# A reordering of VectorE's and ScalarE's helper work in a hybrid encoder kernel: the norm of k between the Fourier sums, and one table sum ahead in each group of seven products

## The chip, the cores and the metric

The kernel runs on one core of one Trainium2 chip. The metric is the device time of one execution in microseconds (us). It is compared between kernels on the same chip.

## The reference

Two encoder layers over 512 positions of 1024 channels, in float32. Cut to its core:

```python
for l in range(DEPTH):                                     # DEPTH = 2
    xf, q, k, v, g_f, g_a = split(x @ w_in[l])
    y_f = real(fft2(xf by group of 128 channels)) @ w_branch_fourier[l]
    q = rope(rms_norm(q, q_norm_g[l])); k = rope(rms_norm(k, k_norm_g[l]))
    y_a = attention(q, k, v) @ w_branch_attn[l]            # 8 query heads, 2 key heads of 64
    mixed = sigmoid(g_f + b0) * y_f + sigmoid(g_a + b1) * y_a
    x = layer_norm(ALPHA * x + mixed @ w_out[l])
    # PEER: product keys choose 16 of 128*128 experts for each of 8 heads
    act = gelu(u[chosen] . x); y_p = sum(softmax(scores) * act * v[chosen])
    x = layer_norm(ALPHA * x + y_p)
```

## The kernel before

The program is written by hand, one in-order list of instructions for each engine, with counting semaphores between them (`x.at(l, n)` is the count that stands after n events in layer l). No scheduler moves anything: the order of the code is the order on the engine. float32 products are made of parts: each operand is split into a high part (`..._h`, `...h`) and a low rest (`..._l`, `...l`), and TensorE does three matmuls for one product (`product`, lines 1561 to 1563). The weights come as pieces of 128 x 2048 through SyncE's queue, and GpSimd splits them (lines 506, 518) where ScalarE doesn't take the high part.

The change touches two places.

**The attention preparation**, once a layer. TensorE has projected q, k, v and the Fourier input. ScalarE copies banks to SBUF; VectorE norms q (`norm_heads`: squares, sum, then `inv_root`, which needs ScalarE's square root, `root`, line 592), ropes it, and forms the low parts. TensorE then makes the position transform, four groups `g`, each with a cosine bank and a sine bank. ScalarE copies the sine bank (`sines`, line 638), and VectorE adds and subtracts the two into `yf` (lines 1114 to 1116), which counts `y_summed`. TensorE fills its time with gate products (`filler`): ten of them, then it waits for all four `y_summed` and both `q_low`, and transposes q in eight steps and, after eight more filler products, k in four (line 1741). Twelve filler products stand among the transposes in all. For k it waits for `k_low_done` (line 1125). Every gate product ends in a sigmoid on ScalarE (`fill_gates`, line 646). Sigmoid, square root and exponential each need their table loaded on ScalarE (ACT_TABLE_LOAD), plain copies need none.

**The groups of seven**, twelve in each layer. For all experts of a group, TensorE computes activations (`up`, four chunks c, two before and two behind the first four products of the group) and multiplies the weighed activations of the group by the table v. This second product is a 2 x 2 block product done with seven multiplications: P1, P2, P3, P5, then `up(1)`, then P4, P7, P6. Each is 12 matmuls (`seven_products`) into two banks, and the products use two pairs of banks in turn:

```python
pe.wait_ge(v_low.sem, v_low.at(l, 7 * k + (i + 1)))
pe.wait_ge(seven_added.sem, seven_added.at(l, 7 * k + (i - 1)))
```

The second line lets product i start only when the product two before it has been added from its banks. That is `add_seven` (line 1428) on VectorE. VectorE also makes the differences of table blocks (`table_sum`, line 1435: 1 and 2 before the gates, 3 and 4 later), multiplies the activations by the gates (`gate_cross`, lines 1374 to 1377; `gate_chunk`, line 1365), forms the sums of their blocks (`sums`, lines 1386 to 1390) and low parts (`raw_lows`, lines 1395 and 1398; `sum_lows`, line 1405). ScalarE makes the high part of a block (line 882), GpSimd its low part (line 552); P4's block waits for table sum 4, P7's for 2, P6's for 3, P5's for 1.

The eleven first groups of a layer have these parts. The last has `gate_chunk` in place of `gate_cross`, `end_lows` in place of `raw_lows`, and neither `sums` nor `sum_lows`.

Of the kernel before, what the change touches and what calls it, by code (L numbers as in the profile page):

```python
# [14 lines left out]
S, D, DEPTH = 512, 1024, 2  # L15
TB, KD = S // P, D // P
GROUPS = 4
HEADS, KV_HEADS, HD = 8, 2, 64
PAIRS = HEADS // KV_HEADS
NORMED = HEADS + KV_HEADS  # L20
# [98 lines left out]
def build(nc, x, stream, keys, ln0, ln1, ln2, qk_gain, gate_bias, consts, out):  # L119
    ctx = ExitStack()  # L120
    with ctx:
# [276 lines left out]
        def y_ready(layer, g):  # L398

            return (y_done.sem, y_done.at(layer, g + 1)) if g < GROUPS - 1 else (used.sem, used.at(layer, P_DFT + 1))  # L400
# [187 lines left out]
        def _(act):  # L588
            def root(count, cols):

                act.wait_ge(root_in.sem, count)
                nc.scalar.activation(rs[:, 1, cols], rs[:, 0, cols], ACT.Sqrt).then_inc(root_out.sem, 1)
# [12 lines left out]
            with act.Fori(0, DEPTH) as l:  # L605
# [20 lines left out]
                for g in range(GROUPS):  # L626
                    act.wait_ge(chan_done.sem, chan_done.at(l, g + 2))
                    nc.scalar.copy(Zh[:, g, :, :].rearrange("p a c -> p (a c)"), bank[CHAN_BANK[g + 1]][:]
                                   ).then_inc(chan_high.sem, 1)
                for g in range(GROUPS):  # L630
                    if g == GROUPS // 2:
                        act.wait_ge(q_roped.sem, q_roped.at(l, 1))
                        for h in range(2):
                            nc.scalar.copy(q_split[:, 2 * h:2 * h + 2, :, 0, :],
                                           qkv[:, 2 * h:2 * h + 2, 0:S].rearrange("p t (h d) -> p t h d", d=HD)
                                           ).then_inc(q_high.sem, 1)
                    act.wait_ge(*y_ready(l, g))
                    nc.scalar.copy(sines[:, g, :], bank[SIN_BANK[g]][:, 0:HALF]).then_inc(sines_copied.sem, 1)
                def fill_gates(u):
# [15 lines left out]
                act.wait_ge(y_summed.sem, y_summed.at(l, GROUPS))  # L655
                fill_gates(-2)
                for i in range(HEADS):
                    if i == HEADS // 2:
                        root(root_in.at(l, 2), slice(TB * HEADS, TB * NORMED))
                    stack_copy(i)  # L660
                act.wait_ge(k_roped.sem, k_roped.at(l, 1))
                nc.scalar.copy(k_split[:, :, :, 1, :],
# [306 lines left out]
        def _(dve):  # L969
# [54 lines left out]
            with dve.Fori(0, DEPTH) as l:  # L1024
# [78 lines left out]
                for g in range(GROUPS):  # L1103
                    if g == GROUPS // 2:
                        for h in range(2):
                            dve.wait_ge(q_high.sem, q_high.at(l, h + 1))
                            nc.vector.tensor_tensor(q_split[:, 2 * h:2 * h + 2, :, 1, :],
                                                    qkv[:, 2 * h:2 * h + 2, 0:S].rearrange("p t (h d) -> p t h d", d=HD),
                                                    q_split[:, 2 * h:2 * h + 2, :, 0, :].bitcast(F32),
                                                    ALU.subtract).then_inc(q_low.sem, 1)  # L1110
                    dve.wait_ge(*y_ready(l, g))
                    dve.wait_ge(sines_copied.sem, sines_copied.at(l, g + 1))
                    yc, ys = bank[COS_BANK[g]], sines[:, g, :]
                    nc.vector.tensor_tensor(yf[:, g, 0:HALF], yc[:, 0:HALF], ys[:, 0:HALF], ALU.subtract)
                    nc.vector.tensor_tensor(yf[:, g, HALF + 1:S], yc[:, 1:HALF], ys[:, 1:HALF], ALU.add)
                    nc.vector.tensor_copy(yf[:, g, HALF:HALF + 1], yc[:, HALF:HALF + 1]).then_inc(y_summed.sem, 1)
                gained(1)
                dve.wait_ge(kv_copied.sem, kv_copied.at(l, 2))
                norm_heads(HEADS, NORMED, TB * HEADS, k_turn, root_out.at(l, 2))
                rope_straight(HEADS, NORMED, TB * HEADS, 1, k_turn)  # L1120
                rope_crossed(HEADS, NORMED, 1, k_turn)
                rope_sum(HEADS, NORMED, k_turn, k_roped)
# [309 lines left out]
                def seven_group(k, par, last):  # L1432
# [13 lines left out]
                    if last:  # L1446
                        gate_chunk(k + 1, 0)
                    else:
                        gate_cross(k + 1, next_par, 0)
                    gate_chunk(k + 1, 1)  # L1450
                    dve.wait_ge(acc_zero.sem, acc_zero.at(l, 1))
                    add_seven(k, par, P1)
                    if not last:
                        sums(k + 1, next_par, 0)
                    add_seven(k, par, P2)
                    if last:
                        end_lows(0, 0)
                    else:
                        raw_lows(k + 1, next_par, 0)
                    add_seven(k, par, P3)  # L1460
                    dve.wait_ge(v_low.sem, v_low.at(l, 7 * k + (P3 + 1)))
                    dve.wait_ge(t_added.sem, t_added.at(l, 4 * k + 2))
                    table_sum(3, b22, b22, b11)
                    add_seven(k, par, P5)
                    dve.wait_ge(t_added.sem, t_added.at(l, 4 * k + 3))
                    table_sum(4, b21, b22, b21)
                    if not last:
                        sum_lows(k + 1, next_par, 0)
                    if last:
                        gate_chunk(k + 1, 2)  # L1470
                    else:
# [635 lines left out]
```

## Time and profile before

| | |
|---|---|
| time, median of 3 runs | 3717.09 us (3716.72 to 3717.18) |
| profiled execution, own time | 3716.72 us |
| its span | 3714.9 us |
| granted TensorE clock, mean | 0.998 |
| TensorE busy | 3669.6 us, 99% of the span |
| TensorE weight loads | 3031.1 us, 82% |
| VectorE busy | 2739.4 us, 74% |
| ScalarE busy | 1152.9 us, 31% |
| GpSimd busy | 2274.0 us, 61% |
| copy of the high part on GpSimd (L518), 316 times | 1319 ns in the mean |

A busy TensorE is one with a matmul under way. The matmuls overlap: one of 512 columns is shown with some 390 ns, and the next starts before it ends. In the timelines a line gives the start in us from the start of the span, the length, engine, line of the kernel, operation, what it writes and reads, and how many are merged into the row; in brackets the idle time of the engine ahead of it and what ended that. Two merged rows may overlap their neighbours a little.

### The profile page before, as it was taken

The page shows a single profiled execution, that of the slowest core. Times are in us where ns is not written, and L with a number is a line of the kernel's source. Part 1 is how long each engine was busy: PE and PEld are TensorE (multiplying, and loading weights), DVE is VectorE, ACT ScalarE, POOL GpSimd, SP SyncE. Part 2 cuts the span into 40 slices and gives each one's busy share as a digit, 9 for nine tenths or more (in the row PEclk, how much of TensorE's full clock was granted, in tenths as well). Part 3 has the DMA queues.
Part 4 walks back from the last instruction along what each step waited for, and adds up shares of the span by engine and source line. Part 5 has one row for each costly group of instructions (what it writes and reads, how often), then busy time and mean ns, then how long its engine had stood idle before and what let it go on. Part 6 is the DMA issues. An engine that isn't in the chain of part 4 may idle for free.

```text
span 3714.9 us, 53665 instructions
## 1 busy us (share of the span) xinstructions
PE 3669.6 (99%) x18336; PEld 3031.1 (82%) x18336; DVE 2739.4 (74%) x4377; ACT 1152.9 (31%) x1725; POOL 2274.0 (61%) x1028
## 2 busy tenths in 40 slices
PE   8999999999999999999999999999999999999998
PEld 7778888888888888888887788888888888888886
DVE  7545999994777577777675469989857775777776
ACT  1651134551111134444125412344411111444440
POOL 6445554336777676667764555543377776666765
PEclk9999999999999999999999999999999999999999
DMA  4122245887545433333221223368865553333332
GB/s 154 69 69 102 103 145 176 243 247 246 206 186 192 158 125 113 135 138 122 91 104 69 80 94 112 140 196 239 247 243 191 198 198 136 116 134 146 113 124 80
DMA packets 230086, 555.05 MB, mean 149 GB/s; under 512 B 10048, under 2 KB 141376, under 8 KB 181440
## 3 DMA queue, kind: packets, MB, share of 16 engines
q1 hardware_dynamic: 47968, 337.14, 25.6%
q10 hardware_dynamic: 181984, 216.17, 17.4%
q8 instruction: 78, 1.28, 0.1%
q14 instruction: 56, 0.46, 0.0%
HBM read 446.32 MB, written 106.95 MB: 149 GB/s over the span
## 4 chain that ended last, share of the span: by engine, by line
PE 94%; DVE 3%; POOL 2%; issue 1%; ACT 0%; DMA 0%; DVEq 0%; POOLq 0%; ACTq 0%
PE bank L1561 29%; PE bank L1562 29%; PE bank L1563 29%; PE bank L1890 2%; PE bank L1891 2%; POOL part_l L506 1%; PE bank L1687 1%; PE bank L1850 1%; PE bank L1675 1%; DVE X L998 1%; DVE X L1000 1%; POOL part_h L518 1%; PE bank L1666 0%; PE bank L1667 0%; DVE stats L984 0%
## 5 line engine op out<-in xcount | busy, mean ns | idle before, releaser
L506 POOL TENSOR_TENSOR part_l<-landing,part_h 128x1024 fp32r<-128x1024 f32 x536 | 1415.3, 2646 | 620.7 <-ACT part_h L751 455.0
L1561 PE MATMUL bank<-XTh,part_h 128*128 128x512 f32 (+1 forms) x2688 | 1047.5, 390 | 5.3 <-ACT Gf L646 2.9
L1563 PE MATMUL bank<-XTh,part_l 128*128 128x512 f32 (+1 forms) x2688 | 1034.0, 385 | 0.0
L1562 PE MATMUL bank<-XTl,part_h 128*128 128x512 f32 (+1 forms) x2688 | 1034.0, 385 | 0.0
L518 POOL TENSOR_SCALAR part_h<-landing 128x1024 fp32r<-128x1024 f32 x316 | 416.9, 1319 | 600.8 <-PE bank L1563 459.2
L1561 PEld LDWEIGHTS bank<-XTh,part_h 128*128 128x128 f32 x2688 | 505.2, 188 | 104.1 <-ACT Gf L646 3.8
L1563 PEld LDWEIGHTS bank<-XTh,part_l 128*128 128x128 f32 x2688 | 505.1, 188 | 101.4
L1562 PEld LDWEIGHTS bank<-XTl,part_h 128*128 128x128 f32 x2688 | 505.6, 188 | 95.8
L552 POOL TENSOR_TENSOR part_l<-vraw,part_h 128x1024 fp32r<-128x1024 f32 x168 | 443.1, 2655 | 179.8 <-ACT part_h L882 179.4
L1561 PE MATMUL bank<-part_h,Wh 128*128 128x512 f32 x1152 | 448.1, 389 | 0.0
L1562 PE MATMUL bank<-part_l,Wh 128*128 128x512 f32 x1152 | 448.1, 389 | 0.0
L1563 PE MATMUL bank<-part_h,Wl 128*128 128x512 f32 x1152 | 448.1, 389 | 0.0
L1322 DVE TENSOR_TENSOR bank<-acts_in,gate 128x512 f32<-128x512 f32 x144 | 302.1, 2144 | 66.8 <-DMA acts_in<-early_acts 59.4
L1343 DVE TENSOR_TENSOR X<-X,bank 128x512 f32<-128x512 f32 x288 | 184.1, 681 | 209.9 <-PE bank L1563 209.9
L831 ACT CAST Wh<-bank 128x512 fp32r<-128x512 f32 x144 | 84.4, 588 | 657.6 <-DVE bank L1322 648.7
L1563 PEld LDWEIGHTS bank<-part_h,Wl 128*128 128x128 f32 x1152 | 216.3, 188 | 45.0
L1562 PEld LDWEIGHTS bank<-part_l,Wh 128*128 128x128 f32 x1152 | 216.3, 188 | 45.0
L1561 PEld LDWEIGHTS bank<-part_h,Wh 128*128 128x128 f32 x1152 | 216.3, 188 | 44.6
L882 ACT CAST part_h<-vraw 128x1024 fp32r<-128x1024 f32 x168 | 171.1, 1046 | 193.8 <-DVE vraw L1435 143.9
L1435 DVE TENSOR_TENSOR vraw<-vraw,vraw 128x1024 f32<-128x1024 f32 x72 | 163.8, 2275 | 50.3 <-POOL part_l L552 50.3
L740 ACT ACTIVATE early<-bank 128x512 f32<-128x512 f32 x144 | 86.3, 599 | 367.8 <-PE bank L1563 327.2
L855 ACT ACTIVATE bank<-bank 128x512 f32<-128x512 f32 x112 | 65.2, 582 | 382.4 <-PE bank L1563 380.2
(214 smaller groups left out, 5908.5 us busy)
## 6 DMA issues: line engine op xcount, KB each, us to landing
landing<-stream SPq DMA_DIRECT2D x268, 1024.0 KB, 4.9
dense_gates<-spill ACTq DMA_DIRECT2D x32, 2048.0 KB, 9.3
gate<-dense_gates ACTq DMA_DIRECT2D x64, 1024.0 KB, 4.9
vraw<-stream SPq DMA_DIRECT2D x48, 1024.0 KB, 4.8
early_acts<-early ACTq DMA_DIRECT2D x144, 256.0 KB, 2.6
acts_in<-early_acts ACTq DMA_DIRECT2D x36, 1024.0 KB, 7.6
LNP<-ln ACTq DMA_DIRECT2D x4, 1024.0 KB, 5.7
X<-x SPq DMA_DIRECT2D x4, 512.0 KB, 7.5
```

The source lines that it names most:

```text
L506: nc.gpsimd.tensor_tensor(halves(part_l[s], h), halves(landing[s], h), halves(part_h[s], h).bitcast(F32), ALU.subtract).then_inc(split.sem, 1)
L518: nc.gpsimd.tensor_scalar(halves(part_h[s], h), halves(landing[s], h), 1.0, 0.0, ALU.mult, ALU.add).then_inc(high_part.sem, 1)
L552: nc.gpsimd.tensor_tensor(unit(part_l, i), block_of(*UNIT_BLOCK[i]), unit(part_h, i).bitcast(F32), ALU.subtract).then_inc(v_low.sem, 1)
L740: nc.scalar.activation(early[:, slot, :], bank[slot][:], ACT.Gelu).then_inc(early_out.sem, 1)
L831: nc.scalar.copy(Wh[:, par, c, :], bank[first_bank + c][:]).then_inc(w_high.sem, 1)
L882: nc.scalar.copy(unit(part_h, i), block_of(*UNIT_BLOCK[i])).then_inc(v_high.sem, 1)
L1322: nc.vector.tensor_tensor(w, acts_in[par][:, c, :], gate[par][:, :, c], ALU.mult).then_inc(w_full.sem, 1)
L1343: ins = nc.vector.tensor_tensor(xs, xs, new, ALU.add)
L1435: nc.vector.tensor_tensor(block_of(*out), block_of(*left), block_of(*right), ALU.subtract).then_inc(t_added.sem, 1)
L1561: nc.tensor.matmul(dst, sth, mvh, start=first, stop=False)
L1562: nc.tensor.matmul(dst, sth, mvl, start=False, stop=False)
L1563: return nc.tensor.matmul(dst, stl, mvh, start=False, stop=last)
```

## The change

Three moves. On ScalarE, the copies of `q_split` go ahead of all four `sines` copies, and the square root for k stands ahead of the third; before, it stood between the fourth and fifth copy of the transposed q. On VectorE, `gained(1)` (k's table with the gain in it) and `norm_heads` of k go ahead of the third `yf`. In a group of seven on VectorE, table sum 3 goes ahead of the second `gate_chunk`, `sums` ahead of P1's addition, `raw_lows` (in the last group `end_lows`) ahead of P2's, `sum_lows` ahead of P3's and table sum 4 ahead of P5's. No operation is added or dropped by the code.

```diff
--- before.py
+++ after.py
@@ -627,13 +627,14 @@
                     act.wait_ge(chan_done.sem, chan_done.at(l, g + 2))
                     nc.scalar.copy(Zh[:, g, :, :].rearrange("p a c -> p (a c)"), bank[CHAN_BANK[g + 1]][:]
                                    ).then_inc(chan_high.sem, 1)
+                act.wait_ge(q_roped.sem, q_roped.at(l, 1))
+                for h in range(2):
+                    nc.scalar.copy(q_split[:, 2 * h:2 * h + 2, :, 0, :],
+                                   qkv[:, 2 * h:2 * h + 2, 0:S].rearrange("p t (h d) -> p t h d", d=HD)
+                                   ).then_inc(q_high.sem, 1)
                 for g in range(GROUPS):
                     if g == GROUPS // 2:
-                        act.wait_ge(q_roped.sem, q_roped.at(l, 1))
-                        for h in range(2):
-                            nc.scalar.copy(q_split[:, 2 * h:2 * h + 2, :, 0, :],
-                                           qkv[:, 2 * h:2 * h + 2, 0:S].rearrange("p t (h d) -> p t h d", d=HD)
-                                           ).then_inc(q_high.sem, 1)
+                        root(root_in.at(l, 2), slice(TB * HEADS, TB * NORMED))
                     act.wait_ge(*y_ready(l, g))
                     nc.scalar.copy(sines[:, g, :], bank[SIN_BANK[g]][:, 0:HALF]).then_inc(sines_copied.sem, 1)
                 def fill_gates(u):
@@ -655,8 +656,6 @@
                 act.wait_ge(y_summed.sem, y_summed.at(l, GROUPS))
                 fill_gates(-2)
                 for i in range(HEADS):
-                    if i == HEADS // 2:
-                        root(root_in.at(l, 2), slice(TB * HEADS, TB * NORMED))
                     stack_copy(i)
                 act.wait_ge(k_roped.sem, k_roped.at(l, 1))
                 nc.scalar.copy(k_split[:, :, :, 1, :],
@@ -1108,15 +1107,15 @@
                                                     qkv[:, 2 * h:2 * h + 2, 0:S].rearrange("p t (h d) -> p t h d", d=HD),
                                                     q_split[:, 2 * h:2 * h + 2, :, 0, :].bitcast(F32),
                                                     ALU.subtract).then_inc(q_low.sem, 1)
+                        gained(1)
+                        dve.wait_ge(kv_copied.sem, kv_copied.at(l, 2))
+                        norm_heads(HEADS, NORMED, TB * HEADS, k_turn, root_out.at(l, 2))
                     dve.wait_ge(*y_ready(l, g))
                     dve.wait_ge(sines_copied.sem, sines_copied.at(l, g + 1))
                     yc, ys = bank[COS_BANK[g]], sines[:, g, :]
                     nc.vector.tensor_tensor(yf[:, g, 0:HALF], yc[:, 0:HALF], ys[:, 0:HALF], ALU.subtract)
                     nc.vector.tensor_tensor(yf[:, g, HALF + 1:S], yc[:, 1:HALF], ys[:, 1:HALF], ALU.add)
                     nc.vector.tensor_copy(yf[:, g, HALF:HALF + 1], yc[:, HALF:HALF + 1]).then_inc(y_summed.sem, 1)
-                gained(1)
-                dve.wait_ge(kv_copied.sem, kv_copied.at(l, 2))
-                norm_heads(HEADS, NORMED, TB * HEADS, k_turn, root_out.at(l, 2))
                 rope_straight(HEADS, NORMED, TB * HEADS, 1, k_turn)
                 rope_crossed(HEADS, NORMED, 1, k_turn)
                 rope_sum(HEADS, NORMED, k_turn, k_roped)
@@ -1447,25 +1446,25 @@
                         gate_chunk(k + 1, 0)
                     else:
                         gate_cross(k + 1, next_par, 0)
+                    dve.wait_ge(v_low.sem, v_low.at(l, 7 * k + (P3 + 1)))
+                    dve.wait_ge(t_added.sem, t_added.at(l, 4 * k + 2))
+                    table_sum(3, b22, b22, b11)
                     gate_chunk(k + 1, 1)
+                    if not last:
+                        sums(k + 1, next_par, 0)
                     dve.wait_ge(acc_zero.sem, acc_zero.at(l, 1))
                     add_seven(k, par, P1)
-                    if not last:
-                        sums(k + 1, next_par, 0)
-                    add_seven(k, par, P2)
                     if last:
                         end_lows(0, 0)
                     else:
                         raw_lows(k + 1, next_par, 0)
+                    add_seven(k, par, P2)
+                    if not last:
+                        sum_lows(k + 1, next_par, 0)
                     add_seven(k, par, P3)
-                    dve.wait_ge(v_low.sem, v_low.at(l, 7 * k + (P3 + 1)))
-                    dve.wait_ge(t_added.sem, t_added.at(l, 4 * k + 2))
-                    table_sum(3, b22, b22, b11)
-                    add_seven(k, par, P5)
                     dve.wait_ge(t_added.sem, t_added.at(l, 4 * k + 3))
                     table_sum(4, b21, b22, b21)
-                    if not last:
-                        sum_lows(k + 1, next_par, 0)
+                    add_seven(k, par, P5)
                     if last:
                         gate_chunk(k + 1, 2)
                     else:
```

VectorE in the first group of seven of the loop, before (rows of waits left out). `vraw` are the table's blocks, `sum_of` the sums of gated activations, `acc` and `X` what the products are added to, `bank` the accumulators:

```order
L1377 TENSOR_TENSOR sum_of_111<-bank,sum_of_111 128x256
...
L1365 TENSOR_TENSOR bank<-bank,gate_123 128x512
...
L1428 TENSOR_TENSOR acc_100<-acc_100,bank 128x512 x2
...
L1386 TENSOR_TENSOR sum_of_111<-sum_of_111,bank 128x256
...
L1388 TENSOR_TENSOR sum_of_111<-sum_of_111,bank 128x256
...
L1390 TENSOR_TENSOR sum_of_111<-bank,sum_of_111 128x256
...
L1428 TENSOR_TENSOR X<-X,bank 128x512 x2
L1395 TENSOR_TENSOR raw_l<-bank,raw_h 128x256
L1398 TENSOR_TENSOR raw_l<-bank,raw_h 128x2x256
...
L1428 TENSOR_TENSOR X<-X,bank 128x512 x2
...
L1435 TENSOR_TENSOR vraw_99<-vraw_99,vraw_98 128x2x512
```

The same place in the changed kernel (most line numbers are one lower):

```order
L1376 TENSOR_TENSOR sum_of_111<-bank,sum_of_111 128x256
...
L1434 TENSOR_TENSOR vraw_99<-vraw_99,vraw_98 128x2x512
...
L1364 TENSOR_TENSOR bank<-bank,gate_123 128x512
...
L1385 TENSOR_TENSOR sum_of_111<-sum_of_111,bank 128x256
...
L1387 TENSOR_TENSOR sum_of_111<-sum_of_111,bank 128x256
...
L1389 TENSOR_TENSOR sum_of_111<-bank,sum_of_111 128x256
...
L1427 TENSOR_TENSOR acc_100<-acc_100,bank 128x512 x2
L1394 TENSOR_TENSOR raw_l<-bank,raw_h 128x256
L1397 TENSOR_TENSOR raw_l<-bank,raw_h 128x2x256
...
L1427 TENSOR_TENSOR X<-X,bank 128x512 x2
```

The addition into `acc_100` is P1's, the next into `X` is P2's. The table sum and the three operations of `sums` now stand in front of P1's addition.

VectorE in the attention preparation of the changed kernel, from the low parts of q on. Before, the second to eighth row stood behind the last `yf`:

```order
L1106 TENSOR_TENSOR q_split<-qkv,q_split 128x16x64
L1033 TENSOR_TENSOR tables<-C,QKG 128x256
L1037 TENSOR_TENSOR tables<-C,QKG 128x8x16 x2
L1044 TENSOR_TENSOR k_turn<-qkv 128x512
L1046 TENSOR_REDUCE rs<-k_turn 128x8
L1048 TENSOR_SCALAR rs<-rs 128x8
L975 RECIPROCAL rs<-rs 128x8
...
L977 SCALAR_TENSOR_TENSOR rs<-rs 128x8
...
L1116 TENSOR_TENSOR yf<-bank,sines 128x256
L1117 TENSOR_TENSOR yf<-bank,sines 128x255
L1118 COPY yf<-bank 128x1
```

The first `yf` of this piece is that of the third group.

ScalarE between the `sines` and the first q transposes, before:

```order
L638 COPY sines<-bank 128x256
...
L646 ACT_TABLE_LOAD
L646 ACTIVATE Gf<-bank,GB 128x512
...
L652 CAST q_stack_68<-bank 128x512
...
L592 ACT_TABLE_LOAD
L592 ACTIVATE rs<-rs 128x8
...
L652 CAST q_stack_69<-bank 128x512
```

And in the changed kernel:

```order
L632 CAST q_split<-qkv 128x16x64 x2
...
L639 COPY sines<-bank 128x256
...
L592 ACTIVATE rs<-rs 128x8
...
L639 COPY sines<-bank 128x256
...
L647 ACT_TABLE_LOAD
L647 ACTIVATE Gf<-bank,GB 128x512
...
L653 CAST q_stack_68<-bank 128x512
```

The square root (`rs`) no longer has a table load of its own, and the two sigmoids behind the k transposes no longer have one either.

## Rows read from the trace of the kernel before

**Rows 1.** The waits of TensorE: engine, line, waited for, total us, times, longest

```profile
PE bank L1561 <- ACT Gf L646: 2.9, 2, 1.4
...
PE bank L1741 <- DVE k_split L1125: 1.3, 2, 0.7
```

**Rows 2.** Busy time by engine in one group of seven: stretch, length, busy (instructions), clock

```profile
1422.40:1463.20 40.80, 40.80 (x182) 33.78 (x181) 30.66 (x38) 16.78 (x21) 28.10 (x12) 1.00 0.36 129
```

**Rows 3.** Timeline of VectorE in that group: start, us, operation [idle before, releaser]

```profile
1431.85 3.30 DVE L1435 TENSOR_TENSOR vraw<-vraw 128x1024 f32<-128x1024 f32 x1
...
1436.59 1.07 DVE L1365 TENSOR_TENSOR bank<-bank,gate 128x512 f32<-128x512 f32 x1
1437.56 1.28 DVE L1428 TENSOR_TENSOR acc<-acc,bank 128x512 f32<-128x512 f32 x2
1438.75 0.42 DVE L1386 TENSOR_TENSOR sum_of<-sum_of,bank 128x256 f32<-128x256 f32 x1
...
1440.03 1.28 DVE L1428 TENSOR_TENSOR X<-X,bank 128x512 f32<-128x512 f32 x2
...
1442.75 1.28 DVE L1428 TENSOR_TENSOR X<-X,bank 128x512 f32<-128x512 f32 x2 [0.50 <-PE bank L1563]
1443.95 2.48 DVE L1435 TENSOR_TENSOR vraw<-vraw,vraw 128x1024 f32<-128x1024 f32 x1
...
1447.55 1.21 DVE L1435 TENSOR_TENSOR vraw<-vraw,vraw 128x1024 f32<-128x1024 f32 x1
```

**Rows 4.** Timeline of GpSimd in that group

```profile
1436.20 2.41 POOL L552 TENSOR_TENSOR part_l<-vraw,part_h 128x1024 fp32r<-128x1024 f32 x1 [2.13 <-ACT part_h L882]
1438.56 2.40 POOL L506 TENSOR_TENSOR part_l<-landing,part_h 128x1024 fp32r<-128x1024 f32 x1
1442.96 2.40 POOL L506 TENSOR_TENSOR part_l<-landing,part_h 128x1024 fp32r<-128x1024 f32 x1 [1.99 <-ACT part_h L878]
```

**Rows 5.** Timeline of TensorE in that group, P3's first matmul

```profile
1439.83 0.39 PE L1561 MATMUL bank<-part_h,sum_h 128*128 128x512 f32 x1
```

**Rows 6.** Timeline of VectorE in the attention preparation of layer 0

```profile
87.95 0.41 DVE L1114 TENSOR_TENSOR yf<-bank,sines 128x256 f32<-128x256 f32 x1
...
88.67 2.34 DVE L1107 TENSOR_TENSOR q_split<-qkv,q_split 128x1024 fp32r<-128x1024 f32 x2
...
91.99 0.42 DVE L1114 TENSOR_TENSOR yf<-bank,sines 128x256 f32<-128x256 f32 x1 [0.24 <-ACT sines L638]
...
92.72 0.41 DVE L1034 TENSOR_TENSOR tables<-C,QKG 128x256 f32<-128x256 f32 x1
...
99.51 0.20 DVE L976 RECIPROCAL rs<-rs 128x8 f32<-128x8 f32 x1
102.37 0.17 DVE L978 SCALAR_TENSOR_TENSOR rs<-rs 128x8 f32<-128x8 f32 x1 [2.66 <-ACT rs L592]
```

**Rows 7.** Timeline of ScalarE there

```profile
87.40 2.00 ACT L634 CAST q_split<-qkv 128x1024 fp32r<-128x1024 f32 x2
...
100.83 1.28 ACT L592 ACT_TABLE_LOAD   x1
...
113.39 1.28 ACT L646 ACT_TABLE_LOAD   x1
```

**Rows 8.** Timeline of TensorE there

```profile
98.12 1.91 PE L1741 MATMUL bank<-C,q_split 128*128 128x128 f32 x16
...
115.42 0.50 PE L1561 MATMUL bank<-XTh,part_h 128*128 128x512 f32 x1 [1.44 <-ACT Gf L646]
```

**Rows 9.** Timeline of TensorE at the change of layers

```profile
1859.58 1.09 PE L1574 MATMUL bank<-C,X 128*128 128x128 f32 x8 [1.34 <-DVE X L1000]
1863.28 0.79 PE L1561 MATMUL bank<-part_h,XTh 128*128 128x512 f32 x1 [2.61 <-issue]
```

**Rows 10.** Busy time by engine and granted clock at the change of layers

```profile
1860.00:1865.00 5.00, 2.39 (x11) 1.87 (x9) 4.80 (x9) 1.07 (x2) 4.92 (x3) 0.77 0.36 131
1865.00:1870.00 5.00, 5.00 (x21) 4.02 (x21) 4.49 (x12) 0.20 (x1) 3.62 (x3) 0.88 0.32 98
```

## The prediction

> **What bounds the kernel now.** I read the waits of TensorE first. The page gives TensorE 3669.6 us busy in a span of 3714.9, so whatever an edit of the helpers brings must come out of 45 us. Of the waits, those at the changed places are small [rows 1]: 1.3 us for `k_split` (two waits, one in each layer) and 2.9 us for the gate `Gf` (two), so 2.1 us a layer. In the other changed place, the twelve groups of seven products in each layer, there is nothing to win: a group takes exactly 40.80 us, TensorE is busy for 40.80 of them and issues 182 matmuls at full clock [rows 2], one about every 0.227 us (40.80/180 that belong to the group). So the question is not what becomes faster but which slack is used up. For that I read VectorE through one group [rows 3], next to GpSimd [rows 4] and the first matmul of P3 [rows 5], and then the three engines in the attention preparation of layer 0 [rows 6 to 8]. Layer 1 repeats both places. Last comes what the clock does after an idle [rows 9, 10].
>
> **The change in the groups of seven.** TensorE's products P1, P2, P3, P5 follow one another, 12 matmuls each, 2.72 us. They use two pairs of banks in turn, so P3 may start only when VectorE has added P1 out of its pair. P3's first matmul starts at 1439.83 [rows 5]. VectorE starts adding P1 at 1437.56 and needs 1.28 [rows 3], so it ends at 1438.84: the slack is 1.0 us. The change puts two things ahead of that addition: the third table sum, which before stood after P3's addition, and the three operations of `sums`, which stood behind P1's.
>
> Step by step from 1436.59, the place where `gate_chunk(k+1, 1)` starts before:
> - The table sum comes first. Both its inputs lie in SBUF, and such an operation and GpSimd's subtraction do not run together: the second table sum takes 3.30 us beside GpSimd, the fourth 1.21 with GpSimd idle, and the third takes 2.48, ending 1.07 after GpSimd's subtraction, which ran from 1442.96 to 1445.36 [rows 3, 4]. At 1436.59 GpSimd has been in P5's subtraction since 1436.20, until 1438.61 [rows 4]. The next subtraction begins at 1438.56, but the table sums before got in between two of GpSimd's. I take 1438.6 + 1.1 = 1439.7.
> - `gate_chunk(k+1, 1)`: 0.97 from start to start (1436.59 to 1437.56). The `sums`: 1.28 (1438.75 to 1440.03), plus 0.1 because the first now waits directly for the gate. P1's addition: 1.28 [rows 3]. Together 3.63, so it ends at 1443.33.
> - TensorE resumes 0.05 later and loses 0.1 more in the first matmul, whose weights wait too (0.50 us for the first after a wait, against 0.39) [rows 8]. So P3 is 1443.48 - 1439.83 = 3.65 us late.
>
> The Trainium skill's page "SBUF — State Buffer", section "SBUF: two separate sides", says that VectorE (with two SBUF inputs) and GpSimd (reading SBUF) hold their shared ports as an exclusive lock for a whole instruction. The trace agrees (3.30 against 1.21 us). If they shared bandwidth instead, the table sum would end nearer 1437.8, and the result would be nearer the first rival below.
>
> Does a second stall follow? P5 needs P2's addition. After P1's come `raw_lows` (about 1.0) and P2's (1.28): 1445.6. P3 ends at 1443.48 + 2.72 = 1446.2, so P5 goes on. `sum_lows` and the fourth table sum move too, but the fourth table sum has the 10.9 us of up(1) to hide in: P4's table is wanted 10.9 us after P5 ends, and P4's addition comes later. Everything in the second half is released by TensorE again and keeps its distance. The start of the next group is also the same, so the stall returns once in each group and isn't made up for: TensorE has no idle to give [rows 2].
>
> The last group of a layer differs. It has a plain `gate_chunk` in place of `gate_cross` and no `sums`. The table sum can start 0.4 us sooner, ahead of P5's subtraction, and P1's addition comes in time. So 11 groups in 2 layers: 22 x 3.65 = 80 us. Bounds of the step: 1.7 us if the table sum is never held up (first rival), 4.8 if a second subtraction of GpSimd goes ahead of it for half its length.
>
> **The change in the attention preparation.** Three moves. ScalarE copies `q_split` ahead of all `sines`, VectorE does the gained tables and the norm of k before the third and fourth `yf`, and k's square root goes up before ScalarE's third `sines`.
>
> What it removes: a table load of 1.28 us at 100.83, and another at 113.39, since no square root stands between the two sigmoids any more [rows 7]. The `Gf` behind the second holds TensorE for 1.44, until 115.42 [rows 8], and `k_split` for 0.65 [rows 1]. With the slow first matmul the k wait is worth 0.7. Of the other, the 1.28 of the load goes. Sum: 2.0 us a layer, 4 in all.
>
> What it adds: TensorE waits for all four `yf` before it transposes q at 98.12 [rows 8]. Before, the fourth began at 91.99 [rows 6] and was done by 92.8. Now:
> - `q_split` is copied from 87.40 to 89.40 [rows 7]. Only then come two `sines`, and the first two `yf` from 89.8 on, 0.73 each (87.95 to 88.67 [rows 6]): 91.3. TensorE's first gate product wants them at 91.3 (98.12 less 30 matmuls of 0.227), so it is 0.1 late.
> - The low part of q, 2.3 [rows 6]: 93.6, or 94.6 with one turn of GpSimd's 1 us copy (the page: 1319 ns in the mean) between. I take 94.6.
> - Gained tables and norm, 7.0 (92.72 to 99.71) [rows 6]: 101.6.
> - Root without a load, 0.4 with its hand-overs, and the three small operations behind it, 0.2 each (the first is 0.17 [rows 6]), 0.6: 102.6. Two `yf`, 1.5: 104.1.
>
> TensorE is late by 104.1 - 98.1 = 6.0, with the first 0.1 it is 6.1. Net of the 2.0 that is 4.1 a layer. Bounds: the 7.0 contain waits for GpSimd. Without any it would be some 3 (the gained table of 256 columns takes 0.41 and nothing in the chain is longer than 512), and TensorE is late by about 1; with one more of GpSimd's 2.4 us operations ahead, 8.5. So between -1 and +6.5 net a layer. k's chain behind isn't late. Before, it ran from 103.0 to 0.65 after TensorE wanted it, and TensorE wants it 12 products of 0.68 and 32 transposes (16 in some 1.7) after 98.12, at 109.8: 7.5 us. Now it starts with the fourth `yf` and has the same 11.6.
>
> The clock: in the change of layers TensorE idles 1.34 us, does eight transposes and idles 2.61 [rows 9], and after that the granted clock is 0.77 and 0.88 in two stretches of 5 us [rows 10]; the level fell from 2.4 to 1.2 GHz for part of them, which costs (0.23 + 0.12) x 5 = 1.75 us. An idle of 6 us is longer, so I add 1.7 a layer.
>
> **Sum.** The profiled execution took 3716.72 us (span 3714.9, 1.8 outside it), 0.4 below the median of 3717.09. 3716.7 + 80 + 2 x (4.1 + 1.7) = 3808.3, so 3808 us.
>
> **Rivals.**
> - *The table sum isn't held up.* Its start lies only 0.4 us behind GpSimd's P5 subtraction [rows 3, 4]; a small shift of order would let VectorE go first, as in the last group. Then it ends at 1437.8, P1's addition at 1441.4, TensorE is 1.7 late: 22 x 1.7 = 37. With the attention's 12: 3766 us. Against it: the start times are set by TensorE and repeat to 0.05 us from group to group. 10%.
> - *The clock falls in every stall.* 22 x 1.75 = 38 us more: 3847 us. For it: the fall in rows 9 after two idles of 4.0 us in all. Against it: 3.65 us are shorter, and in the group nothing else is idle. The Trainium skill's page "TensorE: Matmul & The Clock Gate", Part 1, says that an idle TensorE goes back to the low clock, and here the trace agrees only for the longer idle. 9%.
> - *The slack holds, and the kernel isn't slower.* If the moved work fits before P3, that is, if P1's addition still ends by 1439.8, only the attention counts. If there the four `yf` are in time as well (no GpSimd in the way), the kernel wins the 2.0 us a layer: 3713 us; if not, 3728. For it: VectorE is busy only 30.66 of 40.80 us of a group [rows 2]. Against it: the first idle that its rows show behind the second table sum is the 0.50 at P3's addition [rows 3], and the slack is 1.0 where 3.5 and more are put in. It decides from one point, whether that addition ends before or after P3's first matmul. 8%, nearly all of it at the lower time.
>
> **How the numbers follow.** Forecast 3808 with 73%; alone it has 3795 to 3822, from the attention's bounds and 0.5 us a group. The range of 8 in 10 goes from 3760 to 3835: it takes in the first rival, and leaves out the clock (9%) and the slack that holds (8%). About 0.2%, 7 us, is what a measurement can tell. Slower by over that: 92%. Within it: 7%. Faster by over it: 1%, since the whole gain that the rows hold is 4 us.
>
> **What would show it.** In the changed kernel's list of TensorE's waits a new line, for VectorE's addition into `acc`, 22 times (21 to 24), about 3.5 us each, the groups 44.4 us apart instead of 40.8, the third table sum about 3 us long in them and 1.2 in the last of a layer. A wait of some 6 us for `yf`, twice, ahead of the q transposes, and the waits for `k_split` gone and for `Gf` down to 0.3. Granted clock full in the groups, low for a few us after the `yf` wait. I'm wrong if the third table sum takes 1.2 us, if P2's addition also holds TensorE, or if the clock falls in the groups.

## The result, and the profile after

The changed kernel takes 3816.9 us in the median of four runs (3814.5 to 3822.9), against 3717.1 beside it on the same chip (3716.7 to 3718.7): 99.7 us more, a ratio of 1.027 [1.0252, 1.0288]. The forecast was 3808. Its profiled execution took 3824.81 us (span 3823.0), 108.1 more than the one of before.

The page of the changed kernel, first block: engine, busy us, share of the span, number of instructions.

```profile
PE 3697.9 (97%) x18336; PEld 3045.7 (80%) x18336; DVE 2794.2 (73%) x4377; ACT 1146.7 (30%) x1721; POOL 2297.4 (60%) x1028
```

TensorE was busy in 99% of the span and is now in 97. No engine has become the bound: VectorE still has 73%. So the time went into waits, and the list of TensorE's waits names them (line, waited for, total us, times, longest):

```profile
PE bank L1560 <- DVE acc L1427: 72.4, 22, 3.3
PE bank L1740 <- DVE yf L1118: 12.5, 2, 6.2
...
PE bank L1560 <- POOL part_l L506: 1.8, 4, 0.5
```

Neither of the first two lines existed before. The two lines of [rows 1], `Gf` and `k_split`, are gone from the list. The change reached its aim in the attention, and both places pay for it.

**In a group of seven**, VectorE of the changed kernel (start, us, operation), to be held against [rows 3]; the whole has moved by 68.42 us:

```profile
1500.28 3.30 DVE L1434 TENSOR_TENSOR vraw<-vraw 128x1024 f32<-128x1024 f32 x1
...
1505.02 3.10 DVE L1434 TENSOR_TENSOR vraw<-vraw,vraw 128x1024 f32<-128x1024 f32 x1
1508.04 1.06 DVE L1364 TENSOR_TENSOR bank<-bank,gate 128x512 f32<-128x512 f32 x1
1509.14 0.42 DVE L1385 TENSOR_TENSOR sum_of<-sum_of,bank 128x256 f32<-128x256 f32 x1
...
1510.39 1.28 DVE L1427 TENSOR_TENSOR acc<-acc,bank 128x512 f32<-128x512 f32 x2
```

GpSimd in the same stretch, to be held against [rows 4]:

```profile
1504.63 2.40 POOL L552 TENSOR_TENSOR part_l<-vraw,part_h 128x1024 fp32r<-128x1024 f32 x1 [2.13 <-ACT part_h L881]
1506.99 3.35 POOL L506 TENSOR_TENSOR part_l<-landing,part_h 128x1024 fp32r<-128x1024 f32 x1
```

TensorE, P3's first matmul in three groups in a row; in [rows 5] it had no idle ahead of it:

```profile
1421.36 0.80 PE L1560 MATMUL bank<-part_h,sum_h 128*128 128x512 f32 x1 [3.29 <-DVE acc L1427]
...
1467.29 0.50 PE L1560 MATMUL bank<-part_h,sum_h 128*128 128x512 f32 x1 [3.29 <-DVE acc L1427]
...
1511.72 0.50 PE L1560 MATMUL bank<-part_h,sum_h 128*128 128x512 f32 x1 [3.30 <-DVE acc L1427]
```

What to see: the third table sum starts 0.4 us behind GpSimd's subtraction and takes 3.10, where a free one takes some 1.2. It ends at 1508.12. GpSimd's next operation is shown from 1506.99 but takes 3.35 instead of 2.40, and the table sum ends 1.13 after that start, which fits a wait in its turn. P1's addition starts at 1510.39 instead of 1505.98 (1437.56 + 68.42), and TensorE stands still for 3.30. From 1467.29 to 1511.72 a group takes 44.43 us; before it took 40.80 [rows 2]. From 1421.36 to 1467.29 it took 45.93, and there the first matmul is 0.80 long instead of 0.50. This is the clock, in the same kernel's windows by group (stretch, length, busy by engine, then granted clock, share and GB/s of DMA):

```profile
1320.00:1364.40 44.40, 41.11 (x174) 33.53 (x174) 31.58 (x39) 16.13 (x20) 28.59 (x11) 0.96 0.34 119
1364.40:1408.80 44.40, 41.11 (x169) 33.49 (x168) 30.44 (x38) 16.77 (x21) 26.11 (x11) 0.92 0.33 118
1408.80:1453.20 44.40, 41.11 (x175) 33.55 (x175) 31.59 (x39) 15.29 (x20) 27.51 (x12) 0.96 0.33 118
1453.20:1497.60 44.40, 41.11 (x181) 33.69 (x180) 33.12 (x39) 16.76 (x22) 28.95 (x12) 1.00 0.34 118
```

A value of 0.96 is some 3.6 us at the lower of the two levels, 1.2 of 2.4 GHz (0.04 x 44.4 x 2), and such a group is 1.5 us longer (45.93 against 44.43). Of the 22 groups that wait, nine show it, one of them for twice as long (0.92, and 2.9 us longer).

**In the attention preparation of layer 0**, VectorE, to be held against [rows 6]:

```profile
89.74 0.42 DVE L1116 TENSOR_TENSOR yf<-bank,sines 128x256 f32<-128x256 f32 x1 [2.33 <-ACT sines L639]
...
91.21 3.20 DVE L1106 TENSOR_TENSOR q_split<-qkv,q_split 128x1024 fp32r<-128x1024 f32 x2
94.33 2.61 DVE L1033 TENSOR_TENSOR tables<-C,QKG 128x256 f32<-128x256 f32 x1
...
98.11 2.83 DVE L1044 TENSOR_TENSOR k_turn<-qkv 128x512 f32<-128x512 f32 x1
...
101.91 0.20 DVE L975 RECIPROCAL rs<-rs 128x8 f32<-128x8 f32 x1
...
104.56 0.14 DVE L1118 COPY yf<-bank 128x1 f32<-128x1 f32 x1
```

GpSimd beside it:

```profile
91.80 1.53 POOL L518 TENSOR_SCALAR part_h<-landing 128x1024 fp32r<-128x1024 f32 x1 [6.54 <-issue]
93.42 3.24 POOL L506 TENSOR_TENSOR part_l<-landing,part_h 128x1024 fp32r<-128x1024 f32 x1
```

TensorE there, to be held against [rows 8]:

```profile
104.77 3.67 PE L1740 MATMUL bank<-C,q_split 128*128 128x128 f32 x16 [6.23 <-DVE yf L1118]
...
122.63 0.50 PE L1560 MATMUL bank<-XTh,part_h 128*128 128x512 f32 x1
```

And its granted clock, a window of 5 us in the columns given above:

```profile
105.00:110.00 5.00, 5.00 (x21) 4.61 (x21) 2.50 (x7) 3.81 (x6) 0.00 (x0) 0.50 0.01 3
```

The last `yf` is done at 104.7, and the q transposes start at 104.77 instead of 98.12. Sixteen of them take 3.67 us instead of 1.91, since the clock is at its lower level (0.50). The matmul that stood at 115.42 before, behind the k transposes, now stands at 122.63: 7.2 us a layer, with the gain for `Gf` and `k_split` already in it.

**The account of the profiled execution.** Groups: 22 x (44.41 - 40.80) = 79.4. Attention: 2 x 7.2 = 14.4. Clock in the groups: ten times 1.5 = 15. Together 108.8, where the difference is 108.1.

### The profile page after: what moved, and what is told of

Its sections match the earlier page's. It is cut to its first block, busy times and chain, and to the rows that moved or that the text cites. A ratio compares the mean times of both kernels' runs of the same rounds, so it can differ in the third digit from the quotient of the medians.

```text
span 3823.0 us, 53665 instructions
## 1 busy us (share of the span) xinstructions
PE 3697.9 (97%) x18336; PEld 3045.7 (80%) x18336; DVE 2794.2 (73%) x4377; ACT 1146.7 (30%) x1721; POOL 2297.4 (60%) x1028
## 3 DMA queue, kind: packets, MB, share of 16 engines
q8 instruction: 78, 1.28, 0.1%
## 4 chain that ended last, share of the span: by engine, by line
PE 68%; POOL 15%; issue 13%; DVE 4%; ACT 0%; POOLq 0%; DMA 0%; DVEq 0%; ACTq 0%
PE bank L1560 20%; PE bank L1561 20%; PE bank L1562 20%; POOL part_l L552 7%; POOL part_l L506 7%; PE bank L1889 2%; PE bank L1890 2%; PE bank L1686 1%; PE bank L1849 1%; PE bank L1674 1%; POOL part_h L518 1%; DVE X L997 1%; DVE X L999 1%; PE bank L1665 0%; PE bank L1666 0%
## 5 line engine op out<-in xcount | busy, mean ns | idle before, releaser
L506 POOL TENSOR_TENSOR part_l<-landing,part_h 128x1024 fp32r<-128x1024 f32 x536 | 1435.9, 2684 | 683.5 <-ACT part_h L750 454.1
L1560 PEld LDWEIGHTS bank<-XTh,part_h 128*128 128x128 f32 x2688 | 505.6, 188 | 101.7 <-DVE XTl L1007 3.4
L1560 PE MATMUL bank<-part_h,sum_h 128*128 128x512 f32 x384 | 159.0, 414 | 72.4 <-DVE acc L1427 72.4
L1434 DVE TENSOR_TENSOR vraw<-vraw,vraw 128x1024 f32<-128x1024 f32 x72 | 177.9, 2471 | 50.3 <-POOL part_l L552 50.3
```

Of the source, the lines that this page charges most:

```text
L506: nc.gpsimd.tensor_tensor(halves(part_l[s], h), halves(landing[s], h), halves(part_h[s], h).bitcast(F32), ALU.subtract).then_inc(split.sem, 1)
L1434: nc.vector.tensor_tensor(block_of(*out), block_of(*left), block_of(*right), ALU.subtract).then_inc(t_added.sem, 1)
L1560: nc.tensor.matmul(dst, sth, mvh, start=first, stop=False)
```

## The experiments

Two runs split the change into its halves. The first has only the attention's edits (the first three pieces of the diff), the second only those of the groups (the last piece).

> Only the attention preparation is changed, the groups of seven are as before. Theory: TensorE waits some 6.2 us for the fourth yf in each layer, restarts at the low clock (about 2.8 us lost) and gets 2.0 us back where k_split and the gate's table load no longer hold it, 7.1 us a layer, so 14 us more than before, about 3731 us. Rival: the whole difference of 100 us comes from the groups, and this kernel is within 4 us of before, or up to 4 us faster.

Measured: 3730.3 us, 13.0 over the kernel before, 1.0034 [1.0021, 1.0046], with the wait for `yf` of 12.5 us in two.

> Only the groups of seven are changed. Theory: 22 stalls of 3.3 us plus 0.15 for the slow first matmul, 76 us, and one clock fall in every two or three stalls, 10 to 17 us: 3800 to 3808 us. The two parts are independent, so this and the attention's 14 us add up to the changed kernel's 100. Rival: the two parts enhance each other, and this is below 3790 or above 3812.

Measured: 3806.0 us, 88.7 over it, 1.0232 [1.0215, 1.0249]. Its list of TensorE's waits has the one new line, and the two of [rows 1] as they were:

```profile
PE bank L1561 <- DVE acc L1428: 72.3, 22, 3.3
...
PE bank L1561 <- ACT Gf L646: 2.9, 2, 1.4
...
PE bank L1741 <- DVE k_split L1125: 1.3, 2, 0.7
```

88.7 and 13.0 make 101.7, and the whole change cost 99.7. The halves add up within the spread of the runs, so each can be studied alone.

**Is it GpSimd that makes the third table sum long, or its place?** From the groups' half, the table sum goes one step further up, where GpSimd isn't yet at work:

```diff
+                    dve.wait_ge(v_low.sem, v_low.at(l, 7 * k + (P3 + 1)))
+                    dve.wait_ge(t_added.sem, t_added.at(l, 4 * k + 2))
+                    table_sum(3, b22, b22, b11)
                     if last:
                         gate_chunk(k + 1, 0)
                     else:
                         gate_cross(k + 1, next_par, 0)
-                    dve.wait_ge(v_low.sem, v_low.at(l, 7 * k + (P3 + 1)))
-                    dve.wait_ge(t_added.sem, t_added.at(l, 4 * k + 2))
-                    table_sum(3, b22, b22, b11)
                     gate_chunk(k + 1, 1)
```

> The groups as in the changed kernel, attention as before, but table sum 3 stands one step earlier, ahead of gate_cross, at a time when GpSimd is idle (it ends P3's subtraction at 1434.07 and begins P5's at 1436.20 in the group read before). The same work stands ahead of P1's addition. Theory (the two engines exclude each other): the table sum takes 1.21 us instead of 3.10, P1's addition ends 1.9 us earlier, and TensorE stalls 1.5 us plus 0.15 a group, 22 times, 36 us, with no clock fall: about 3753 us. Rival (what counts is the amount of work ahead of the addition, and the table sum is slow by its operands): the stall stays at 3.3 us and the time above 3790.

Measured: 3758.7 us, 41.4 over the kernel before, 1.0111 [1.0094, 1.0128]. VectorE:

```profile
1526.29 1.23 DVE L1435 TENSOR_TENSOR vraw<-vraw,vraw 128x1024 f32<-128x1024 f32 x1
...
1531.31 1.27 DVE L1428 TENSOR_TENSOR acc<-acc,bank 128x512 f32<-128x512 f32 x2
```

TensorE at P3:

```profile
1532.64 0.50 PE L1561 MATMUL bank<-part_h,sum_h 128*128 128x512 f32 x1 [1.55 <-DVE acc L1428]
```

The window of that group:

```profile
1523.00:1565.60 42.60, 41.05 (x181) 33.69 (x180) 31.34 (x38) 16.77 (x21) 28.05 (x12) 1.00 0.34 123
```

The same operation on the same data takes 1.23 us, just before GpSimd's subtraction, and 3.10 just behind its start. The wait falls from 3.30 to 1.55, and the granted clock is full in every group. From one P3 to the next it is 42.64 us, so 22 x 1.84 = 40.5 of the 41.4. This is the price of moving the operations at all, and close to the 1.7 a group that the first rival had for a table sum that isn't held. Of the other 47.3 us of the groups' half, the hold behind GpSimd is 22 x 1.77 = 39, and about 8 are left for the clock, which falls in some groups after the longer idle. The four runs lie within 0.6 us, all with a mean granted clock of 0.998. Those of the groups' half lie over 11, and their clocks go with their times: 0.997 at 3799.4, 0.996 at 3803.7, 0.995 at 3808.3, 0.994 at 3810.7. What spreads is the clock.

**And the three `sums`?** From the groups' half, they go back behind P1's addition, where they were:

```diff
                     gate_chunk(k + 1, 1)
-                    if not last:
-                        sums(k + 1, next_par, 0)
                     dve.wait_ge(acc_zero.sem, acc_zero.at(l, 1))
                     add_seven(k, par, P1)
+                    if not last:
+                        sums(k + 1, next_par, 0)
```

> The groups as in the changed kernel, attention as before, but the three sums stand behind P1's addition again. Theory: P1's addition ends 1.4 us earlier (stall of 2.0 instead of 3.3), but the sums now stand between it and P2's addition, which ends about 1.1 us after P3 does, so P5 waits in turn: two stalls of 2.0 and 1.1 us a group, 22 times, 68 us and 3 to 6 for slow first matmuls. The total of the waits stays, cut into two short ones. If the clock falls only after one idle longer than some 3 us, there is no fall in the groups, and the time is 3788 to 3792. Rival A: P5 doesn't wait, and the time is about 3765. Rival B: the clock falls as often as with one long stall, and the time is about 3803.

Measured: 3797.8 us, 80.5 over the kernel before, 1.0217 [1.02, 1.0234], 6 above the expectation. Its waits:

```profile
PE bank L1561 <- DVE acc L1428: 42.1, 22, 1.9
PE bank L1561 <- DVE X L1428: 21.5, 21, 1.0
```

Taking 1.3 us away ahead of P1 shortens its wait by 1.4, and a second wait appears, for P2's addition (into `X`), of 1.0. The sums are work that must be done between two products wherever they stand. What missed, here and in the run before, was the price of a wait: one that the list shows with x us costs x + 0.3, as the 3.30 that came to 3.61 and the 1.55 that came to 1.84 show. By the rows about 0.16 of it is the overlap of two matmuls that is lost (0.39 shown, 0.227 from start to start), about 0.1 the slower first matmul. Two waits a group make it 44.37 us from one P3 to the next, and 22 x 3.57 = 78.5 is all of what the profiled execution lost (3796.0, 78.6 over the kernel before).

In that execution the clock fell in one group, the first of layer 0, behind the wait of 1.9. It made the group only 0.3 us longer: while TensorE was slow, P2's addition came in time, and the second wait, shown 21 times and not 22, fell away. The other three runs took 1.1 to 2.7 us more, at a mean granted clock of 0.995 or 0.996 instead of 0.998, so it fell more often there. How often in the groups isn't shown.

**How long may TensorE stand before the clock falls?** From the groups' half, P1's addition goes behind `raw_lows`:

```diff
-                    dve.wait_ge(acc_zero.sem, acc_zero.at(l, 1))
-                    add_seven(k, par, P1)
                     if last:
                         end_lows(0, 0)
                     else:
                         raw_lows(k + 1, next_par, 0)
+                    dve.wait_ge(acc_zero.sem, acc_zero.at(l, 1))
+                    add_seven(k, par, P1)
                     add_seven(k, par, P2)
```

> The groups as in the changed kernel, attention as before, and raw_lows (in the last group end_lows) goes ahead of P1's addition too. This lengthens the one stall of a group. Theory: P1's addition ends 1.5 to 1.7 us later, P3 is 5.1 us late, 22 times, 112 us, and as the idle is longer than the 3.3 us after which the clock fell in 8 of 22 stalls, it now falls in nearly every one, 1.7 us each: 3860 to 3868 us. Rival: a fall doesn't depend on the length of the idle, it stays at about 8 of 22, and the time is 3840 to 3847.

Measured: 3876.8 us, 158.9 over the kernel before, 1.0425 [1.041, 1.0441], above the expected range. Its wait in the list:

```profile
PE bank L1561 <- DVE acc L1428: 109.6, 24, 4.9
```

P3's first matmul in one group:

```profile
1515.92 0.79 PE L1561 MATMUL bank<-part_h,sum_h 128*128 128x512 f32 x1 [4.91 <-DVE acc L1428]
```

The window of that group:

```profile
1506.60:1554.50 47.90, 42.99 (x182) 35.07 (x181) 32.78 (x39) 16.78 (x22) 29.04 (x11) 0.93 0.31 109
```

Now the clock falls in all 22 groups; a value of 0.93 is 6.7 us at the lower level (0.07 x 47.9 x 2). A group takes 47.9: 40.80, 4.91 of idle, 0.3, and 1.9 for the clock. So, in the profiled executions, the idle of 1.6 us brought no fall in 22 (the run with the table sum further up), the 1.9 one, the 3.3 eight (groups' half) and nine (whole change), the 4.9 all 22. The lower level starts partly within the idle, where it costs nothing, which is why 6.7 us of it cost only 1.9: the granted clock is 0.50 from 1514 to 1515, in the midst of the idle, and the first matmul behind it, 0.79 long, is already slow. The account of the 158.9 is 22 x 7.1 = 156 and the waits of the two last groups, 0.86 each and 0.3 with it. The expectation had 6.8 a group and nothing for the last ones.

The Trainium skill's page "TensorE: Matmul & The Clock Gate", Part 1, says that an idle TensorE goes back to the low clock. The runs agree at 4.9 us and at the 6.2 for `yf`, in every case, and at 3.3 us in less than half of the cases.

**Which of the attention's edits costs the 13 us?** One run has the `q_split` copies ahead of the `sines` alone, the other leaves those in their old place and has k's norm and root up.

```diff
+                act.wait_ge(q_roped.sem, q_roped.at(l, 1))
+                for h in range(2):
+                    nc.scalar.copy(q_split[:, 2 * h:2 * h + 2, :, 0, :], ...
+                                   ).then_inc(q_high.sem, 1)
                 for g in range(GROUPS):
-                    if g == GROUPS // 2:
-                        act.wait_ge(q_roped.sem, q_roped.at(l, 1))
-                        for h in range(2): ...
```

> The kernel before with the q_split copies alone ahead of the sines. Theory: the first yf moves from 87.2 to 89.8 us and the low part of q ends at about 94.4, but the last two yf end near 96, ahead of the 98.1 at which TensorE wants them: no wait for yf, less than 1 us in all, 3717 to 3719. Rival: this move alone makes the wait of 6 us, and the time is about 3731.

Measured: 3718.3 us, 1.0001 [0.9992, 1.001], and no wait for `yf`: the last of them is done at 95.7.

The other run, from the attention's half:

```diff
-                act.wait_ge(q_roped.sem, q_roped.at(l, 1))
-                for h in range(2): ...
                 for g in range(GROUPS):
                     if g == GROUPS // 2:
+                        act.wait_ge(q_roped.sem, q_roped.at(l, 1))
+                        for h in range(2): ...
                         root(root_in.at(l, 2), slice(TB * HEADS, TB * NORMED))
```

> The changed attention preparation with the q_split copies back at their old place, ahead of the third sines; groups as before. Theory: the norm of k starts at 91.0 us instead of 94.3 and so before GpSimd's piece (91.7), which then blocks it less. The fourth yf ends between 98.7 and 101, TensorE waits 0.6 to 3 us for it and gets 2.1 back, without a fall of the clock: -1.5 to +1 us a layer, 3714 to 3719. Rival: the norm ahead of the yf costs the full 6 us wherever it starts, and the time is 3729 to 3731.

Measured: 3714.2 us, 0.9991 [0.9982, 1.0001], 3.7 less than before. VectorE:

```profile
90.92 0.41 DVE L1033 TENSOR_TENSOR tables<-C,QKG 128x256 f32<-128x256 f32 x1
...
91.66 0.68 DVE L1044 TENSOR_TENSOR k_turn<-qkv 128x512 f32<-128x512 f32 x1
...
93.78 1.97 DVE L977 SCALAR_TENSOR_TENSOR rs<-rs 128x8 f32<-128x8 f32 x1 [0.28 <-ACT rs L592]
95.79 0.97 DVE L978 TENSOR_TENSOR rs<-rs 128x8 f32<-128x8 f32 x1
...
98.57 0.15 DVE L1118 COPY yf<-bank 128x1 f32<-128x1 f32 x1
```

GpSimd:

```profile
91.64 1.60 POOL L518 TENSOR_SCALAR part_h<-landing 128x1024 fp32r<-128x1024 f32 x1 [6.52 <-issue]
93.33 2.40 POOL L506 TENSOR_TENSOR part_l<-landing,part_h 128x1024 fp32r<-128x1024 f32 x1
```

TensorE:

```profile
98.77 1.97 PE L1740 MATMUL bank<-C,q_split 128*128 128x128 f32 x16 [0.51 <-DVE yf L1118]
```

Neither edit costs anything alone; together they cost 13. With the q copies in their old place VectorE starts k's norm at 90.92, before GpSimd takes up its pieces at 91.64, and the gained table takes 0.41 and the squares 0.68. With the q copies first it starts at 94.33, in the midst of GpSimd's work, and the same two take 2.61 and 2.83. The last `yf` is done 6.0 us later (104.7 against 98.7): 3.4 from the later start, 4.4 from these two operations, 0.9 from those between them, less 2.6 that come back, since without the q copies first the small operations behind the root lie beside GpSimd's and are long (1.97 and 0.97 for 0.17 each; the first ends at 95.75, GpSimd's at 95.73).

**The aim, without the price.** From the kernel before: the root ahead of the first gates, and k's high copy two stack copies up.

```diff
                 act.wait_ge(y_summed.sem, y_summed.at(l, GROUPS))
+                root(root_in.at(l, 2), slice(TB * HEADS, TB * NORMED))
                 fill_gates(-2)
-                for i in range(HEADS):
-                    if i == HEADS // 2:
-                        root(root_in.at(l, 2), slice(TB * HEADS, TB * NORMED))
-                    stack_copy(i)
-                act.wait_ge(k_roped.sem, k_roped.at(l, 1)) ...
-                for i in range(HEADS, HEADS + 4):
+                for i in range(HEADS + 4):
+                    if i == HEADS - 2:
+                        act.wait_ge(k_roped.sem, k_roped.at(l, 1)) ...
```

> The kernel before with two moves on ScalarE alone: k's square root goes ahead of the first gate's sigmoid (so behind the last sines, before the table load), and k's copy into k_split goes ahead of the seventh copy of a transposed q. VectorE keeps its old order, so the four yf stay in time. Theory: two table loads a layer are gone, k's chain ends before TensorE wants it, TensorE gets back 0.8 us at k_split and 1.3 at the gate, 2.1 us a layer: 3713.2 us, 0.11% below before. Rival: ScalarE, which now waits for the root's input until 99.7 us with the gate and the q copies queued behind, becomes late for the second half of the q transposes, and the time is equal or above.

Measured: 3713.3 us over eleven runs, 4.6 less than before, 0.9988 [0.9979, 0.9997]. ScalarE of it:

```profile
99.65 0.21 ACT L592 ACTIVATE rs<-rs 128x8 f32<-128x8 f32 x1 [7.86 <-DVE rs L974]
99.88 1.28 ACT L646 ACT_TABLE_LOAD   x1
101.17 0.69 ACT L646 ACTIVATE Gf<-bank,GB 128x512 f32<-128x512 f32 x1
...
112.31 1.46 ACT L646 ACTIVATE Gf<-bank,GB 128x512 f32<-128x512 f32 x2
```

The loads at 100.83 and 113.39 in [rows 7] have gone, and with them the waits for `Gf` and `k_split`. This version beats both kernels, and VectorE's order isn't touched. The Trainium skill's page "ScalarE: Activation LUTs", section "What ACT_TABLE_LOAD costs", gives 1283 ns for the load and some 1380 ns of drain besides. The load agrees (1.28 us); the drain doesn't show here, as the next ACTIVATE starts 1.29 us after the load did. The measurement decides.

## Where the prediction held and where it missed

- **TensorE has nothing to give, so only slack is used up.** Held: the whole difference stands in two new waits and the clock behind them.
- **The third table sum is held by GpSimd.** Predicted to end at 1439.7; measured 1505.02 + 3.10 - 68.42 = 1439.70. The run with the sum further up shows that it is GpSimd's operation that holds it. The Trainium skill's page "SBUF — State Buffer", section "SBUF: two separate sides", has the lock for a whole instruction; 3.10 against 1.23 us agrees.
- **P3 is 3.65 us late in 22 groups.** Measured 3.61 (44.41 - 40.80). Held, with 79.4 us for 80.
- **No stall for P5, and none in the last group of a layer.** Held. VectorE in the last group of layer 0, where the third table sum starts 0.14 us before GpSimd and isn't held, with GpSimd's operation, which is long in its place:

```profile
1817.51 1.08 DVE L1364 TENSOR_TENSOR bank<-bank,gate 128x512 f32<-128x512 f32 x1
1818.50 1.22 DVE L1434 TENSOR_TENSOR vraw<-vraw,vraw 128x1024 f32<-128x1024 f32 x1
...
1818.64 3.36 POOL L552 TENSOR_TENSOR part_l<-vraw,part_h 128x1024 fp32r<-128x1024 f32 x1 [2.13 <-ACT part_h L881]
```

- **The clock in the groups.** Missed. The sum had nothing for it, and the rival had it in every group or in none. It falls in nine of 22, at 1.5 us each, not 1.75. By the prediction's own sign ("if the clock falls in the groups") this step was wrong, although the time came out near. The argument against the rival, "3.65 us are shorter" than the idles of [rows 9], was from a single case of 4.0 us in all and said nothing on where between the two the border lies. It is no border: the same idle of 3.3 us brings a fall in some groups and not in others, and in the groups' half it is another set of groups. What decides between them is open. This term is 15 us in the profiled execution. In the median run it is what is left, 99.7 - 79.4 - 14.4 = 5.9, which would be four falls. The mean granted clocks bear out that there are fewer: 0.994 in the two runs of 3816.8 and 3816.9 us, 0.995 at 3814.5, against 0.992 at 3822.9 and in the profiled execution.
- **The attention.** The last `yf` was predicted at 104.1 and was done at 104.7; the wait of 6.1 was 6.23, with 0.2 of restart. The mechanism is right: the chain of k's norm, a little longer than before (7.6 from the gained table's start at 94.33 to the reciprocal's at 101.91, for 6.8 from 92.72 to 99.51), now stands ahead of two `yf`. That its length came from GpSimd was a bound in the prediction, and the bound is real: only 2.4 us, from 90.92 to 93.31, in the run without the q copies first. So the 7.0 us that the prediction carried over from the old place were right in part by luck: there other steps of the chain were long, at the new one the gained table (2.61) and the squares (2.83). Before, the two products of the small gained tables and the scaling of the sums:

```profile
93.06 3.54 DVE L1038 TENSOR_TENSOR tables<-C,QKG 128x128 f32<-128x128 f32 x2
...
97.95 1.53 DVE L1049 TENSOR_SCALAR rs<-rs 128x8 f32<-128x8 f32 x1
```

- **The clock behind that wait.** Mis-sized: 1.7 predicted, 2.8 measured (from the first sixteen transposes of q to the next sixteen 7.31 us, 104.77 to 112.08, instead of 4.49, 98.12 to 102.61). The price had been read from a stretch in which TensorE was partly idle; here the lower level falls on transposes and matmuls that are packed. So the attention costs 7.2 a layer by the profile, where 5.8 were forecast, and 6.5 by the runs with this half alone.

Of the 8.9 us by which the median lies above the forecast, the clock in the groups has about 6 and the attention about 3.

## What to carry to other kernels

Where the bounding engine has no idle, a reordering of its helpers can only win the waits that its list shows, and is paid from the slack of every event that stands behind what was moved: count the work put ahead of each and hold it against that slack, in every round of the loop. When VectorE and GpSimd share their work, the start of an operation with two SBUF inputs decides its length, so a step that is moved by half a microsecond can become two microseconds longer, and two moves that are free alone can be dear together. A wait of the bounding engine is dearer than its idle, by 0.3 us each here, and the clock may come on top.

## What the runs showed of the hardware

- An idle of 3.3 us in otherwise full work makes the granted clock fall in 8 or 9 of 22 cases and not in the others; 1.6 us in none of 22, 1.9 us in one, 4.9 us in all. A fall costs 1.5 to 1.9 us, the double one 2.9, and 0.3 where it did away with the next wait. It is also what makes the time of such a kernel spread (3814.5 us at a mean clock of 0.995, 3822.9 at 0.992).
- Transposes of 128 columns run at the lower level at half speed too: sixteen in 3.67 us instead of 1.91.
- VectorE and GpSimd take turns: an operation of VectorE that is ready during one of GpSimd's gets in ahead of GpSimd's next, though that follows directly, and that one is then long (the third table sum, started at 1505.02, ends at 1508.12; GpSimd's next, from 1506.99, takes 3.35 us instead of 2.40).
